# State space matrices and convolution taps of a group in one DRAM row, loaded by one transfer

## The diff under test

`mat` and `conv` become one DRAM tensor with rows of 1280 bf16 values: the state space matrices in columns 0 to 639, the tap matrices in 640 to 1279. Both are still written by transfers of their own. A group is loaded by one transfer of 320 KB and two of `cs` in place of `mat`, two of `cs` and `conv`; the semaphore counts 48 a group in place of 64.

```diff
-    mat_d = dr("mat", [32, 128, 640], "Internal", BF16)
-    conv_d = dr("conv", [32, 128, 640], "Internal", BF16)
+    mat_d = dr("mat", [32, 128, 1280], "Internal", BF16)
...
-                        e.dma_start(out=mat_d[4 * ch:4 * ch + 4, :, :].rearrange("g p n -> p g n"), in_=mo).then_inc(f_st, 16)
+                        e.dma_start(out=mat_d[4 * ch:4 * ch + 4, :, 0:640].rearrange("g p n -> p g n"), in_=mo).then_inc(f_st, 16)
...
-                        e.wait_ge(mt_ld[n % 5], 64 * (n // 5 + 1))
+                        e.wait_ge(mt_ld[n % 5], 48 * (n // 5 + 1))
...
-                        e.dma_start(out=mats[n % 5][:, 0:640], in_=mat_d[g, :, :]).then_inc(mt_ld[n % 5], 16)
+                        e.dma_start(out=mats[n % 5], in_=mat_d[g, :, :]).then_inc(mt_ld[n % 5], 16)
                         for h in range(2):
                             e.dma_start(out=cst1[n % 5][64 * h:64 * h + 64, :], in_=cs_d[g, :, :]).then_inc(mt_ld[n % 5], 16)
-                        e.dma_start(out=mats[n % 5][:, 640:1280], in_=conv_d[g, :, :]).then_inc(mt_ld[n % 5], 16)
...
-                            e.dma_start(out=conv_d[4 * n:4 * n + 4, :, :], in_=o_taps[4 * n:4 * n + 4, :, :]).then_inc(t_cv, 16)
+                            e.dma_start(out=mat_d[4 * n:4 * n + 4, :, 640:1280], in_=o_taps[4 * n:4 * n + 4, :, :]).then_inc(t_cv, 16)
```

## The computation

```python
def odd_mixer(h, w_in, lam_re, lam_im, log_dt, b_re, b_im, c_re, c_im, d,
              glu_w, glu_b, dw, ln_g, ln_b, pw, w_out):
    z = h @ w_in
    Wc, Wd = S5_WIDTH, CONV_WIDTH              # 512 and 512
    su, gc, ca, cb, gd = jnp.split(z, [Wc, 2 * Wc, 2 * Wc + Wd, 2 * Wc + 2 * Wd], axis=-1)
    y = s5_ssm(su, lam_re, lam_im, log_dt, b_re, b_im, c_re, c_im, d)   # 32 groups of 16 channels, 64 states
    ya, yb = jnp.split(y @ glu_w + glu_b, 2, axis=-1)
    ssm_out = ya * jax.nn.sigmoid(yb) * jax.nn.silu(gc)
    conv_out = conformer_conv(ca, cb, dw, ln_g, ln_b, pw) * jax.nn.silu(gd)   # causal, 31 taps
    return jnp.concatenate([ssm_out, conv_out], axis=-1) @ w_out

# in each layer: x <- x + rms_norm(mixer(rms_norm(x, pre)), post)
```

## The kernel as it stood

| | |
|---|---|
| time, median of 3 | 1775.34 us (1759.2 to 1777.93) |
| profiled execution: time, span of its slowest core | 1749.3 us, 1747.1 us |
| PE busy | 1382.5 us (79%) |
| DVE, ACT, POOL busy | 900.6, 716.1, 439.0 us |
| PE busy from 1050 to 1320 us (first pass) | 225.84 of 270 us, granted clock 0.93, DMA share 0.77 |
| PE busy from 1380 to 1550 us (second pass) | 122.68 of 170 us, granted clock 0.88, DMA share 0.83 |

### One profiled run, no edit

How to read it: one execution, slowest core, us unless ns; L and a number is a source line. 1 busy time by engine, 2 the same in 40 slices (tenths; PEclk the granted TensorE clock), 3 DMA queues, 4 the chain that set the end, 5 groups by cost and what they waited for, 6 DMA issues and landing times.

```text
span 1747.1 us, 26751 instructions; the slowest of 8 cores (1725.8 to 1747.1 us)
## 1 busy us (share of the span) xinstructions
PE 1382.5 (79%) x7527; PEld 653.8 (37%) x7672; DVE 900.6 (52%) x1451; ACT 716.1 (41%) x1174; POOL 439.0 (25%) x526
## 2 busy tenths in 40 slices
PE   2766699969999998787999876679996468773895
PEld 1433344334434443342444333335552134441342
DVE  2544343245444334465675756745673267763643
ACT  3544254456644454464332325522234223334231
POOL 2311233523123432412334231200002000124022
PEclk9878899979999999898999998979997679996998
DMA  9255632573334112774435337698862677964666
GB/s 208 92 140 125 109 85 71 101 147 99 97 92 99 43 37 49 192 232 164 107 90 132 100 89 239 207 209 210 227 186 67 179 194 205 227 151 83 189 111 107
DMA packets 178206, 239.72 MB, mean 137 GB/s; under 512 B 23656, under 2 KB 137064, under 8 KB 177168
## 3 DMA queue, kind: packets, MB, share of 16 engines
q1 hardware_dynamic: 113760, 140.64, 26.1%
q0 software_dynamic: 18736, 51.21, 19.1%
q10 hardware_dynamic: 45568, 46.16, 9.8%
HBM read 186.60 MB, written 82.61 MB: 154 GB/s over the span
## 4 chain that ended last, share of the span: by engine, by line
PE 47%; DMA 15%; DVE 12%; issue 11%; ACT 6%; POOL 4%; ACTq 2%; SPq 1%; DVEq 1%; POOLq 0%
PE pR L924 13%; PE pR L1069 10%; DMA out<-prep 6%; PE pXY L1026 3%; PE pS L998 3%; DMA buf<-conv 3%; DMA buf<-g 2%; PE pR L1049 2%; PE pR L936 2%; DVE buf L652 2%; DMA poolw<-e_pool_w 2%; POOL lnt L1841 2%; PE pR L1151 2%; ACT snst L1336 1%; DMA buf<-prep 1%
## 5 line engine op out<-in xcount | busy, mean ns | idle before, releaser
L924 PE MATMUL pR<-hT,Wr 128*128 128x512 bf16 x1237 | 311.7, 399 | 35.6 <-ACT hT L1200 14.5
L1069 PE MATMUL pR<-hT,buf 128*128 128x512 bf16 x1097 | 273.0, 399 | 30.1 <-DVE t L1618 21.8
L1362 ACT ACTIVATE PTt<-pS,biasb 128x1024 bf16<-128x1024 f32 (+3 forms) x160 | 157.7, 985 | 146.0 <-PE pS L1003 92.4
L924 PEld LDWEIGHTS pR<-hT,Wr 128*128 128x128 bf16 x1280 | 123.7, 102 | 184.5 <-issue 70.8
L1069 PEld LDWEIGHTS pR<-hT,buf 128*128 128x128 bf16 x1120 | 111.3, 101 | 162.7 <-issue 59.8
L1049 PE MATMUL pR<-Wr 128*128 128x512 bf16 x435 | 109.7, 400 | 33.9 <-DVE prep L1569 30.6
L1218 ACT ACTIVATE tb<-pR 128x512 f32<-128x512 f32 x120 | 71.2, 595 | 141.0 <-PE pR L924 65.6
L1787 POOL TENSOR_TENSOR ost<-ost,half 128x1 f32<-128x1 f32 x64 | 36.4, 570 | 354.2 <-DVE ost L1573 325.4
L1751 POOL TENSOR_TENSOR ul<-ul 128x526 f32<-128x526 f32 (+3 forms) x80 | 88.9, 1112 | 128.0 <-ACT ul L1344 110.2
L1382 ACT ACTIVATE prep<-pR 128x512 bf16<-128x512 f32 x94 | 55.8, 593 | 127.7 <-PE pR L1049 98.1
L1026 PE MATMUL pXY<-PTt,buf 128*64 128x512 bf16 (+3 forms) x640 | 91.7, 365 | 13.6 <-ACT PTt L1362 13.1
(11 more groups left out here) (250 smaller groups left out, 2457.7 us busy)
## 6 DMA issues: line engine op xcount, KB each, us to landing
xb<-x SPq DMA_DIRECT2D x64, 512.0 KB, 5.1
out<-prep SPq DMA_DIRECT2D x32, 512.0 KB, 3.6
buf<-cs ACTq DMA_DIRECT2D x128, 128.0 KB, 4.8
out<-prep POOLq DMA_DIRECT2D x32, 512.0 KB, 5.8
Wr<-e_w POOLq DMA_DIRECT2D x40, 256.0 KB, 8.5
buf<-o_w POOLq DMA_DIRECT2D x40, 256.0 KB, 5.4
buf<-mat ACTq DMA_DIRECT2D x64, 160.0 KB, 4.5
buf<-conv ACTq DMA_DIRECT2D x64, 160.0 KB, 5.7
```

The lines of the kernel that those rows point to most:

```text
L924: ins = e.matmul(rb(it), lhsT=w[:, q, :], rhs=hT[:, q, c * 512:(c + 1) * 512], start=(q == 0), stop=(q == 7))
L1069: ins = e.matmul(rb(it), lhsT=w1[n % 8][:, q, :], rhs=hT[:, q, c * 512:(c + 1) * 512], start=(q == 0), stop=(q == 7))
L1362: e.activation(out=PT[g % 2][:, :, off:512], in_=pS[:, :].rearrange("p (h t) -> p h t", h=2)[:, :, off:512], func=AF.Exp, scale=scale, bia ...
```

## Forecast, written ahead of the run

The prediction took TensorE as the largest part of the state space chain, halting now and then for group loads. Issues 6, landing 2 and packets 2 make 10 us, less some given back, 8 us: 1,767 us, range 1,748 to 1,784 us.

## On the chip

The kernel now needs 0.51% less time.

| | before | changed |
|---|---|---|
| median of 22 executions each | 1754.73 us (1748.22 to 1854.73) | 1746.16 us (1734.14 to 1878.44) |
| ratio | | 0.9949, 95% interval 0.9929 to 0.9969 |
| profiled execution: time; span | 1749.3 us; 1747.1 us | 1749.48 us; 1747.3 us |

The kernel became 0.5% faster, about 9 us (0.0051 x 1755). The 22 executions of before include the three that gave 1775.34 us. The highest times of both are executions with a lower clock on one die, which the ratio leaves out. The two profiled executions have the same span, so the slowest core's page cannot show the gain; it has to be looked for at the place of the change, and over all eight cores.

The account below looks back on a forecast made before the run.

Parts of the forecast that it names:

- the base: Whole kernel: the 8 us saving was taken off 1775.34 us, the median of three executions, giving 1,767 us.
- The place: State space part, 1,050 to 1,600 us: saved issues shorten the path only at both batches' starts and in some tight groups.
- The issue term: ScalarE's queue: 64 issues of 0.601 us go, 38 us in all; about ten groups gain 0.6 us each, 6 us.
- The landing term: Group loads: the second cs half, now last, lands in 4.9 us against 5.7 us for the convolution load; 2 us counted.
- The packet term: ScalarE's DMA queue: 8,192 packets fewer, a double one saving 15 ns; 8 us of engine time, 2 us of it showing.
- Given back: After the shortened load waits: the next wait, on g or on VectorE, takes over, reducing 10 us to 8 us.
- The way to a slower kernel: DMA engines: doubled transfer delays cs, g and SyncE's stores, ten waits last 1.5 us longer, 1,790 us; over 1% slower: 0.08.

## Looking back

### Why the prediction was near in its difference and wrong in its time

**The main cause.** A group's loads are three transfers in place of four, and the V matmul (the group's first matmul) waits for all of them at the start of a pass, where the DMA engines are full (share 0.96, 258 GB/s). With the rows kept at 1280 bytes and only the two transfers made one, the kernel took 0.9970 of before (0.9953 to 0.9988); with the rows of 2560 bytes kept and a fourth transfer of 2 KB added, 0.9993 (0.9974 to 1.0012). The change itself measured 0.9949 (0.9929 to 0.9969), and TensorE's waits for these loads fell from 31.9 to 25.2 us (mean of eight cores). In these waits the longer rows have a part too: they were 28.4 us with three transfers and short rows, and 29.3 us with four and long rows. What both do can be seen in the first 16 us of the second pass, where the group loads share full engines with 1 MB loads of SyncE's queue. ScalarE's queue moved 138 GB/s there before, 153 with three transfers and short rows, 152 with four and long rows, and 173 in the changed kernel, while both queues together stayed at 275 and 272 GB/s.

**The step that failed: the base.** The prediction took 8 us off 1775.34 us, the median of three executions, and gave 1,767 us with 1,748 to 1,784. Over 22 executions the kernel before has a median of 1754.73 us, 20.6 us lower; two of the three lay 27 us or more above the fastest of the 22 (1748.22 us), and the profiled execution, 1749.3 us, already lay below all three. The changed kernel's 1746.16 us falls just under the range. The forecast ratio, 1767 / 1775.34 = 0.9953, and the measured 0.9949 agree, but this is in part luck: the sum had 6 us for the issues, 2 for the landing and 2 for the packets, less 2, and the last two gains did not come as they were reckoned.

**The place.** It was said that the gain lies where TensorE stands for a group's loads, at the starts of the passes. So it was: 5.6 of the 6.7 us are in the first four groups of the two passes, in waits that end with the DMA.

**The issue term, 6 us: about ten groups at 0.6 us.** The saving on the queue is real, as the 320 KB issue costs 0.339 us, and the taps' was 0.601. But with the queue held 0.4 us a group again by a copy on ScalarE, without any transfer, only 1.3 us of the waits came back (25.2 to 26.5), and the two passes, the stretches in which the groups run, stayed as short (424.8 us against 425.5; before 430.4). The time with this hold, 0.9977 (0.9960 to 0.9995), lies between before and the changed kernel and leaves room for a part by the queue. So the issue's time is not the main price: a fourth transfer of 2 KB, its issue included, brought back about 4 us of the waits (25.2 to 29.3) and left no gain in the time that is clear of the noise (0.9993).

**The landing term, 2 us: `cs` is last now and lands sooner than the taps did.** Wrong. With the taps' load moved ahead of the `cs` loads and nothing else changed, the time was 1.0010 and the waits 31.3 us, and the `cs` loads went from 4.9 to 6.5 us to landing in the changed kernel. Which load is last does not matter here; the last one is waited for as long.

**The packet term, 2 us: a double packet saves a quarter of one.** Mis-sized. The 60 ns were a mean over packets of 4 to 2048 bytes; those that the change doubles took 77.0 ns, and the doubled ones 149.4 ns, so that a double packet saves 4.6 ns and not 15. That is 8,192 x 4.6 ns / 16 = 2.4 us of engine time in place of 8, and the queue's share of the engines was 9.8% of the span in both kernels. The long rows with four transfers measured 0.9993. Where they do count, in the waits at the start of the second pass (17.7 us with three transfers and short rows, 14.7 us in the changed kernel), it is with a larger part of the full engines for ScalarE's queue (153 and 173 GB/s), a way that the prediction did not have. Whether this shows in the time (0.9970 against 0.9949) is within the noise.

**Given back.** 2 us were taken off for the next wait. The idle time before the V matmul fell by 4.2 us where the waits for loads fell by 6.7 us: 2.5 us turned into waits on `g`, the convolution's input that is loaded once for four groups. The size agrees with the 2 us, but the rise of the waits on `g` has a standard error of 2.0 us over the cores, so it is hardly shown.

**The way to a slower kernel,** the doubled transfer holding up everything behind it, did not come as a loss: the `cs` loads did land later (6.5 us after the issue where it was 4.9), but the waits on `g` rose by 2.5 us only (20.9 to 23.4 in the mean), less than what was won.

**What stays open.** What in a transfer costs the waits, beside its 0.6 us of queue: a whole transfer brings 16 small packets and a landing of its own, and no run took these apart. Why ScalarE's queue gets more of the full engines with fewer transfers and longer rows was not tested by itself; that this larger part is what shortens the waits is read from nine traces in which the two go together. Also about 4 of the 9 us, within an interval of some 3.5 us either way, lie in no stretch that one profiled execution of each can show.

### What to carry to other kernels

Count transfers before bytes where a consumer waits for a set of loads and the DMA engines are full: joining two loads that are always fetched and awaited together gave 0.3 to 0.5% here, and one more load of 2 KB took it back. Join them with the partitions as the outermost dimension of both sides, as both kernels that gained did: joined by a leading broadcast the kernel was 10.5% slower, and cut by halves of the partitions 0.8% slower. Look also at what else is in flight: where the engines are full, a queue's loads can land sooner at the expense of another queue, without any engine time being freed. And take the base of a forecast from all times at hand, the profiled execution too: with effects of half a per cent, the scatter of three executions is larger than the change.

### What was not expected of the hardware

- A load whose source has a leading broadcast dimension of 2 ran on two DMA engines (two closing packets of 4 bytes a transfer, not 16), made the next issue of ScalarE's queue take 3.6 us, and the kernel 10.5% slower.
- The issue of a 320 KB transfer in 128 rows takes 0.339 us, one of 2 KB in 16 rows at the end of a group 0.584 us: the place in a burst of issues appears to set it, not the size. The 160 KB loads show the same: 0.326 us for the first of a group, 0.601 us for the fourth, 0.450 us when it was issued second.
- Halves of 64 partitions with 2560 bytes each took 10.5% of the DMA engines' time, the same bytes as whole transfers 9.8%.
- A packet's time was nearly in proportion to its bytes, in the mean of eight cores: 77.0 ns for 1280 bytes, 149.4 ns for 2560 bytes. Doubling the rows saved 2.4 us of the engines' time for 8,192 packets.
- With the DMA engines full, fewer transfers and longer rows moved bandwidth from SyncE's queue to ScalarE's: 138 to 173 GB/s in the first 16 us of the second pass, with both queues together at 275 and 272 GB/s.
